# Recurrence units one step further apart, and a last stage in blocks of 384, 384 and 256 columns

### What does this kernel compute?

```python
h = rmsnorm(x, g_mix)
p = h @ w_in                       # lru_x, lru_gate, sc_b, sc_c, sc_v, gate_lru, gate_sc
# A: recurrence
xc = causal_dwconv(lru_x, lru_conv_w) + lru_conv_b          # 4 taps
r = sigmoid(xc @ w_a + b_a); i = sigmoid(xc @ w_x + b_x)    # block-diagonal
log_a = -8 * softplus(-lam) * r
h_t = exp(log_a) * h_{t-1} + sqrt(1 - exp(2 * log_a)) * (i * xc)
y_lru = (gelu(lru_gate) * h_t) @ lru_w_out
# B: short gated convolution
y_sc = (sc_b * causal_dwconv(sc_c * sc_v, sc_conv_w)) @ sc_w_out
x = x + (sigmoid(gate_lru) * y_lru + sigmoid(gate_sc) * y_sc) @ w_o
u = causal_dwconv(rmsnorm(x, g_ffn) @ ffn_w_up, ffn_conv_w) # 3 taps
x = x + (silu(u_gate) * u_val) @ ffn_w_down
out = rmsnorm(x, g_final)
```

### What was edited?

In the recurrence: unit i's slot on TensorE now holds the projection of unit i + 3 (unit 0 holds 2 and 3), into three buffers `ab`. ScalarE begins the convolution of unit i + 2 late in unit i. VectorE's order is turned round: it scans unit i - 1, puts one tap of unit i + 1 at each of three places, and narrows at the end of unit i. `rr` is one buffer, the scan writes over its input. ScalarE makes both exps before the second gate's tanh (units 0 to 23); the second gate of units 22 and 23 has banks of its own. Half of the scaling of the projection weights moves from ScalarE to VectorE. The window's norm factors are spread by four products of a broadcast column with the identity. Two weight slots are exchanged.

In the last stage: blocks of 384, 384 and 256 columns in place of four of 256; eight banks opened before the last gate is there, in place of six; the sum over channels by a product with a matrix of ones that leaves it on every partition, the last channel's square added by a second product into the same bank; the factor by ScalarE's log and exp; norms of an earlier block one at a time between the additions; of the last block four of the 16 norms by GpSimd and ScalarE. In the last feed-forward unit both taps of the gate half come first.

```diff
-TB = 4
-TBW = 256
-FSTAT_AT, FCAST_AT = 4, 8
+FBLK = ((0, 384), (384, 384), (768, 256))
+TB = 3
+FSTAT_AT = 2
+NTAIL = 4
...
-        plan[8 * w - 2][1].append(("rs", w, 0))
-        plan[8 * w - 2][2].append(("rs", w, 1))
+        plan[8 * w - 3][2].append(("rs", w, 0))
+        plan[8 * w - 2][0].insert(0, ("rs", w, 1))
...
+def lx_units(i):
+
+    return [2, 3] if i == 0 else [i + 3] if i + 3 < NU else []
...
-        ab = [at("ab%d" % i, [128, 1027], F32, R_D + 4128 * i) for i in range(2)]
-        xc = [at("xc%d" % i, [128, 1024], F32, R_D + 8256 + 4096 * i) for i in range(2)]
-        rr = [at("rr%d" % i, [128, 1024], F32, R_D + 16448 + 4096 * i) for i in range(2)]
-        ii = [at("ii%d" % i, [128, 1024], F32, R_D + 24640 + 4096 * i) for i in range(2)]
-        xcb = at("xcb", [128, 1024], BF16, R_D + 32832)
+        ab = [at("ab%d" % i, [128, 1027], F32, R_D + 4128 * i) for i in range(3)]
+        xc = [at("xc%d" % i, [128, 1024], F32, R_D + 12384 + 4096 * i) for i in range(2)]
+        rr = at("rr", [128, 1024], F32, R_D + 20576)
+        ii = [at("ii%d" % i, [128, 1024], F32, R_D + 24672 + 4096 * i) for i in range(2)]
+        xcb = at("xcb", [128, 1024], BF16, R_D + O_DG)
...
+                    for b in range(4):
+                        s0 = 88 + 4 * p[2] + b
+                        last = pe.matmul(ps[:, bk, 128 * b:128 * (b + 1)], lhsT=sm[:, s0:s0 + 1].to_broadcast([128, 128]),
+                                         rhs=identf[:, :], start=True, stop=True)
...
+                if gate_bank(i, 1) == 4:
+                    pe.wait_ge(tanh_done, 2 * i + 1)
+                else:
+                    pe.wait_ge(z_done, 24)
+                    pe.wait_ge(tanh_done, 2 * i)
                 gate_matmul(i, 1)
                 for p in PLAN[i][1]:
                     piece(p)
...
-                if i + 2 < NU:
-                    lx_project(i + 2)
+                for u in lx_units(i):
+                    lx_project(u)
...
+        def up_taps(u):
+
+            return ((0, 0), (1, 0), (0, 1), (1, 1)) if u == NFC - 1 else ((0, 0), (0, 1), (1, 0), (1, 1))
...
+            def fin_sum(tb):
+
+                w = FBLK[tb][1]
+                pe.wait_ge(facc_done, (KC - 2) * (tb + 1))
+                if tb == 0:
+                    pe.wait_ge(fin_added, 8)
+                elif tb >= 2:
+                    pe.wait_ge(fin_done, KC * (tb - 1))
+                pe.matmul(ps[:, 6 + tb % 2, 0:w], lhsT=onesf[:, :], rhs=facc[tb % 2][:, 0:w], start=True, stop=False)
+                pe.wait_ge(fsq_done, KC * (tb + 1))
+                pe.matmul(ps[:, 6 + tb % 2, 0:w], lhsT=onesf[:, :], rhs=fsq[(KC * tb + KC - 1) % 4][:, 0:w],
+                          start=False, stop=True).then_inc(result, 1)
...
+            for m in range(8):
+                if m >= 2:
+                    pe.wait_ge(acc_out, 8 * NGRP - (1 if m < 5 else 0))
...
+                if which == 0:
+                    if i >= 1:
+                        act.wait_ge(u_done, i)
+                    dst = rr
+                else:
+                    if i >= 2:
+                        act.wait_ge(scan_done, i - 1)
+                        act.wait_ge(state_done, min(i - 1, NPRE))
+                        if i - 2 >= 16:
+                            act.wait_ge(hh_done, min(i - 17, 8))
+                    dst = ii[i % 2]
...
+            def decay(i):
+                c = i % 8
+                act.wait_ge(tanh_done, 2 * i + 1)
+                act.wait_ge(tap_done, 3 * i + 3)
+                if i < NPRE:
+                    act.wait_ge(lh_out, i + 1)
+                act.activation(out=ab[i % 3][:, 0:1024], in_=rr[:, :], func=AF.Exp, scale=sm[:, 8 + c:9 + c],
+                               bias=sm[:, 8 + c:9 + c]).then_inc(a_done, 1)
+                act.activation(out=rr[:, :], in_=rr[:, :], func=AF.Exp, scale=sm[:, c:c + 1],
+                               bias=sm[:, c:c + 1]).then_inc(a2_done, 1)
+
             for i in range(NU):
-                q, c = i % 2, i % 8
                 gate_tanh(i, 0)
-                if i >= 1:
+                if i == 0:
+                    xc_start(1)
+                else:
                     for p in PLAN[i - 1][2]:
                         read_piece(p)
                 if acc_place(i, 0) is not None:
                     sc_acc(acc_place(i, 0))
-                if i + 1 < NU:
-                    xc_start(i + 1)
-                gate_tanh(i, 1)
+                if i < NPRE:
+                    decay(i)
...
                 for p in PLAN[i][0]:
                     read_piece(p)
+                gate_tanh(i, 1)
                 if acc_place(i, 1) is not None:
                     sc_acc(acc_place(i, 1))
-                act.wait_ge(tanh_done, 2 * i + 1)
-                act.wait_ge(tap_done, 3 * i + 3)
-                if i < NPRE:
-                    act.wait_ge(lh_out, i + 1)
-                act.activation(out=ab[q][:, 0:1024], in_=rr[q][:, :], func=AF.Exp, scale=sm[:, 8 + c:9 + c],
-                               bias=sm[:, 8 + c:9 + c]).then_inc(a_done, 1)
-                act.activation(out=rr[q][:, :], in_=rr[q][:, :], func=AF.Exp, scale=sm[:, c:c + 1],
-                               bias=sm[:, c:c + 1]).then_inc(a2_done, 1)
+                if i >= NPRE:
+                    decay(i)
+                if i == 0:
+                    tile_squares(9)
+                if i in (5, 13):
+                    tile_squares(10 + i)
                 act.wait_ge(a2_done, i + 1)
...
+                if 1 <= i < NU - 2:
+                    xc_start(i + 2)
...
+            def fin_root(tb):
+
+                w, bk = FBLK[tb][1], 6 + tb % 2
                 act.wait_ge(result, RESULT_NO[("fst", tb)])
-                if tb >= 1:
-                    act.wait_ge(frs_done, tb)
-                act.activation(out=sm[:, 80:82], in_=ps[:, 6, 0:2], func=AF.Sqrt, scale=1.0 / D,
-                               bias=sm[:, 72:73]).then_inc(frms_done, 1)
+                ln = ps[:, bk, 0:w] if tb < TB - 1 else rsb[:, :]
+                act.activation(out=ln, in_=ps[:, bk, 0:w], func=AF.Ln, scale=1.0 / D,
+                               bias=sm[:, 72:73]).then_inc(fln_done, 1)
+                act.wait_ge(fln_done, tb + 1)
+                act.activation(out=ps[:, bk, 0:w], in_=ln, func=AF.Exp, scale=-0.5).then_inc(frs_done, 1)
...
+            fin_root(TB - 1)
+            act.wait_ge(frs_done, TB)
+            act.activation(out=rsb[:, :], in_=rsb[:, :], func=AF.Exp, scale=-0.5).then_inc(rsb_done, 1)
+            for i in range(NTAIL):
+                k = KC - NTAIL + i
+                act.wait_ge(ptail_done, i + 1)
+                act.activation(out=fin_cols(TB - 1, k), in_=fin_cols(TB - 1, k), func=AF.Copy,
+                               scale=colp(P_G3 + k)).then_inc(atail_done, 1)
...
+            def scale_weights(h):
+
+                dve.wait_ge(wst_in[h % 2], 16 * (h // 2 + 1))
+                for k in range(8):
+                    kk = 8 * (h % 2) + k
+                    dve.tensor_scalar(out=wlx[:, h // 2, kk, :], in0=wst[h % 2][:, k, :], scalar1=colp(P_G1 + kk),
+                                      scalar2=None, op0=ALU.mult).then_inc(w_scaled_v, 1)
+
+            def scan(i):
+                q, k, c = i % 2, i // 8, i % 8
+                dve.wait_ge(u_done, i + 1)
+                dve.wait_ge(a_done, i + 1)
+                if k >= 1:
+                    dve.wait_ge(state_done, i - 7)
+                dst = ii[q][:, :] if k < NWIN else hs[q][:, 2:W]
+                dve.tensor_tensor_scan(out=dst, data0=ab[i % 3][:, 0:1024], data1=ii[q][:, :],
+                                       initial=sm[:, 16 + c:17 + c], op0=ALU.mult, op1=ALU.add).then_inc(scan_done, 1)
...
             for i in range(NU):
-                q, k, c = i % 2, i // 8, i % 8
+                q = i % 2
+                if i >= 1:
+                    scan(i - 1)
+                if i == 1:
+                    lx_scale(2)
+                    keep_state(0)
+                    scale_weights(5)
+                if i + 1 < NU:
+                    conv_tap(i + 1, 0)
+                if i >= 2:
+                    keep_state(i - 1)
+                if i in (0, 2, 3):
+                    scale_weights(4 + i)
                 if i >= 1:
                     for p in PLAN[i - 1][2]:
                         read_piece(p)
-                if i in (6, 14):
-                    window_diag((i + 2) // 8, 0)
-                if i + 1 < NPRE:
-                    lx_scale(i + 1)
-
                 for p in PLAN[i][0]:
                     read_piece(p)
-                if i + 1 < NU:
-                    conv(i + 1)
-                for p in PLAN[i][1]:
-                    read_piece(p)
+                if 1 <= i < NU - 2:
+                    lx_scale(i + 2)
                 dve.wait_ge(tanh_done, 2 * i + 2)
                 dve.scalar_tensor_tensor(out=ii[q][:, :], in0=ii[q][:, :], scalar=1.0, in1=xc[q][:, :],
```

(156 more changed lines are left out.)

179 lines of the change are left out of this document (71 added, 108 removed).

### What does the profiler show before the change?

How to read it: one execution, slowest core, us unless ns; L and a number is a source line. 1 busy time by engine, 2 the same in 40 slices (tenths; PEclk the granted TensorE clock), 3 DMA queues, 4 the chain that set the end, 5 groups by cost and what they waited for, 6 DMA issues and landing times.

```text
span 2001.3 us, 30574 instructions; the slowest of 8 cores (1994.4 to 2001.3 us)
## 1 busy us (share of the span) xinstructions
PE 1882.6 (94%) x11714; PEld 1148.3 (57%) x11714; DVE 1075.7 (54%) x1207; ACT 768.5 (38%) x879; POOL 112.4 (6%) x192
## 2 busy tenths in 40 slices
PE   0898998998989999999999999999999999999986
PEld 0444454454556666666666656556565565655666
DVE  5768788887762111112465453654536545365447
ACT  5489778667882001101223313122131221312243
POOL 0000000000000000000000000000000000000035
PEclk9898999999999999999999999999999999999998
DMA  9955945227546554456664526445364453644504
GB/s 268 264 157 135 189 118 108 30 32 117 74 66 114 81 79 69 64 77 88 134 123 78 85 48 100 76 72 85 49 99 78 71 85 51 98 78 70 85 1 169
DMA packets 42287, 193.65 MB, mean 97 GB/s; under 512 B 4000, under 2 KB 18592, under 8 KB 22944
## 3 DMA queue, kind: packets, MB, share of 16 engines
q0 software_dynamic: 18432, 132.65, 42.5%
q1 hardware_dynamic: 23712, 59.05, 9.6%
HBM read 315.94 MB, written 8.39 MB: 162 GB/s over the span
## 4 chain that ended last, share of the span: by engine, by line
PE 73%; DVE 10%; ACT 6%; DMA 5%; issue 4%; SPq 0%; DVEq 0%; ACTq 0%; POOL 0%; POOLq 0%
PE ps L628 30%; PE ps L392 17%; PE ps L648 12%; PE ps L581 4%; PE ps L430 3%; PE ps L467 3%; DVE xc L1056 3%; PE ps L675 2%; DMA wox<-w_o 2%; DVE rr L1148 2%; DVE ii L1141 1%; DMA xm<-xmT 1%; DMA xT<-xpT 1%; DMA xf<-xpT 1%; DVE ab L1036 1%
## 5 line engine op out<-in xcount | busy, mean ns | idle before, releaser
L628 PE MATMUL ps<-h2T,slab 128*128 128x342 bf16 x4128 | 600.6, 307 | 0.0
L628 PEld LDWEIGHTS ps<-h2T,slab 128*128 128x128 bf16 x4128 | 399.9, 97 | 200.5 <-issue 2.9
L430 PE MATMUL ps<-hT,slab 128*128 128x342 bf16 (+1 forms) x1456 | 236.0, 318 | 22.0 <-ACT sb_c L769 11.2
L648 PE MATMUL ps<-gated,slab 128*128 128x512 bf16 x1152 | 250.1, 379 | 0.0
L392 PE MATMUL ps<-hT,slab 128*128 128x342 bf16 x1536 | 230.5, 308 | 0.0
L1266 DVE TENSOR_TENSOR xr<-ps,xr 128x1024 f32<-128x1024 f32 x144 | 172.1, 1218 | 98.5 <-PE ps L648 98.2
L1233 DVE SCALAR_TENSOR_TENSOR acv<-upv,par_s,acv 128x1024 f32<-128x1024 f32 x88 | 112.7, 1280 | 196.0 <-ACT acv L940 196.0
L430 PEld LDWEIGHTS ps<-hT,slab 128*128 128x128 bf16 x1456 | 145.6, 101 | 111.7 <-issue 28.3
L392 PEld LDWEIGHTS ps<-hT,slab 128*128 128x128 bf16 x1536 | 149.5, 97 | 75.8
L648 PEld LDWEIGHTS ps<-gated,slab 128*128 128x128 bf16 x1152 | 112.7, 98 | 134.7
L1233 DVE SCALAR_TENSOR_TENSOR acg<-upg,par_s,acg 128x1024 f32<-128x1024 f32 x88 | 112.7, 1281 | 117.1 <-ACT acg L940 117.1
(11 more groups left out here) (134 smaller groups left out, 1853.4 us busy)
## 6 DMA issues: line engine op xcount, KB each, us to landing
slab<-w_up POOLq DMA_DIRECT2D x44, 1024.0 KB, 10.2
slab<-w_inp POOLq DMA_DIRECT2D x36, 1024.0 KB, 11.6
slab<-w_dn POOLq DMA_DIRECT2D x22, 1024.0 KB, 10.7
xt<-xw SPq DMA_DIRECT2D x16, 1024.0 KB, 5.6
xm<-xmT SPq DMA_DIRECT2D x16, 514.0 KB, 14.3
xs<-xmT SPq DMA_DIRECT2D x48, 171.0 KB, 5.6
xf<-xpT SPq DMA_DIRECT2D x16, 512.0 KB, 19.6
wst<-w_lx SPq DMA_DIRECT2D x8, 1024.0 KB, 17.2
```

The lines of the kernel that those rows point to most:

```text
L430: last = pe.matmul(ps[:, bk, 0:c1 - c0], lhsT=wv[:, k, w0:w0 + 128], rhs=hT[:, k, c0:c1], start=(k == 0), stop=(k == KC - 1))
L628: last = pe.matmul(ps[:, 3 * wi + g, 0:GW], lhsT=wv[:, k, wi * 128:wi * 128 + 128], rhs=h2T[:, g, k, :], start=(k == 0), stop=(k == KC - 1))
L648: last = pe.matmul(ps[:, d0 + nb, :], lhsT=wd[cl // 2][:, cl % 2, m * 128:(m + 1) * 128], rhs=gated[H % 2][:, cl, nb * 512:(nb + 1) * 512] ...
```

### How fast was the old version?

| | |
|---|---|
| time, median of 3 runs (range) | 2000.59 us (1999.82 to 2001.35) |
| profiled execution, its own time | 2002.89 us |
| its span (core 4, the slowest) | 2001.3 us |
| spans of the 8 cores | 1994.4 to 2001.3 us |
| busy: TensorE / VectorE / ScalarE / GpSimd | 1882.6 / 1075.7 / 768.5 / 112.4 us |
| mean granted TensorE clock, core 4 | 0.985 |
| 150 to 200 us: TensorE / VectorE / ScalarE busy, clock | 44.21 / 40.14 / 46.58 us, 0.90 |
| 300 to 350 us: the same | 44.36 / 40.59 / 41.95 us, 1.00 |
| 550 to 600 us: the same | 44.59 / 33.02 / 41.29 us, 0.93 |
| 1700 to 1800 us: TensorE busy, clock | 100.00 us, 1.00 |
| 1975 to 1990 us: TensorE / VectorE busy, clock | 9.93 / 11.40 us, 0.91 |
| 1990 to 2001 us: the same | 1.19 / 6.41 us, 0.50 |

### What was expected?

The prediction took TensorE to bound nearly the whole kernel, with gains only where it idles or runs at half clock. Recurrence 24, end 10 and last gate 3 us sum to 37 us, so 1964 us, range 1949 to 1986.

### What happened to the run time?

The edit hardly moved the run time (-0.27%).

Against the kernel before, the changed one takes 0.9973 of the time (95% interval 0.9962 to 0.9983), that is 5.4 us of 2000 us less (3.4 to 7.6); the medians of undisturbed executions are 1994.8 and 2000.0 us. The forecast of 1964 us, 36 us less, missed by 31 us. (A minority of executions, in which the cores of one die run at a lower clock, is left out everywhere.)

A forecast was written before the change was run, and what follows sets the result against it.

The forecast's parts named there:

- nearly the whole kernel is bound by TensorE, and that only its idle stretches can be won: Whole kernel: TensorE busy 1882.6 of 2001.3 us; gains only where it idles or runs at half clock.
- the third buffer and the earlier start take away VectorE's wait for ScalarE and the gate's wait for the tanh: Recurrence: VectorE's 41.2 us wait for ScalarE should go; the second gate's tanh wait, 20.7 us, comes from VectorE being behind.
- I take back 20 us of idle time, and 4 us of clock: Recurrence, 100 to 600 us: of TensorE's 39.1 us idle, 20 us won, plus 4 us from stretches at 0.90 and 0.93 clock.
- the prediction's own warning: Recurrence: late VectorE narrowing stops TensorE's next unit, 1.5 us in each of 32 units, 48 us lost, 2016 us; slower 0.05.
- The end, "10 us less": After TensorE's last product: addition about 1 us, sum, log and exp 4, norms 4.7, store 3; 13 us replaces 22.6.
- The last gate's wait and tap order, "3 us less": Last stage: the last gate's 3.7 us wait is covered by two more banks and the tap order, 3 us less.

The follow-up runs named there:

- changed, two loads held back: Changed kernel, the two window 2 loads right behind those unit 5 waits for held back until window 1's first projection is done; 0.9961 of the kernel before.
- changed without both: Changed kernel without the transposed input loads of windows 1 and 2 and without the loads of their last input tile; 0.9858 of the kernel before.

### Why was the prediction wrong?

**Main cause.** The recurrence works in 32 units, numbered from 0, eight for each window of 1024 positions. Of units 1 to 22, the two in which TensorE makes the first projection of window 1 or 2 gave back 15.7 us of the 19.2 us by which the twenty others became faster (20.0 and 16.7 us as units 6 and 14 before, 26.6 and 25.8 us as units 5 and 13 after). TensorE waits there for transposed input whose buffer it has itself just freed. In unit 5 the two transfers take 20 and 24 us, and the faster order leaves about 14. With the loads of that input left out, the changed kernel took 21 us less (0.9869 of the kernel before), of which 16.7 are in the recurrence and 3.1 at the very end for another reason (below). The kernel before, with the same loads left out, took 2.2 us less. What one sees as a saved wait in the kernel before was also the time in which these transfers ran.

**That nearly the whole kernel is bound by TensorE, and that only its idle stretches can be won: right.** From the merge to the last stage's first product it is 1319.8 and 1319.7 us.

**That the third buffer and the earlier start take away VectorE's wait for ScalarE and the gate's wait for the tanh: right in the mechanism.** 41.2 us fell to 2.4, 20.7 to 0.7.

**"I take back 20 us of idle time, and 4 us of clock": the step that failed.** The forecast had the recurrence 24 us shorter; it went from 472.1 to 474.4 us. Of the 26.3 us missing, 16.7 came back when the loads of the transposed input were left out. The sum looked only at the waits of the kernel before and not at what would become the next bound. A row for it was in the profile: TensorE already waited 1.1 us for the transposed input in unit 6, with the DMA engines busy throughout that stretch (share 1.01 from 200 to 250 us), which says that this transfer had no slack left there. For the next window, in unit 14, no wait showed it beforehand. The clock followed the waits: a granted mean of 0.86 from 200 to 250 us (0.97 before) and 0.93 from 300 to 350 (1.00 before).

A smaller part was in the prediction's own warning that VectorE, which now narrows the convolution's output at the end of a unit, would stop TensorE's next unit: waits for the narrowed input rose from 2.8 to 19.3 us, 3.4 us ahead of unit 23 and 5.0 and 4.8 us ahead of units 30 and 31. From unit 29 on TensorE has no projection left to fill the time. Unit 0 took over one projection and is 6.9 us longer; units 23 to 30 have one less and are still 2.9 us longer, so 9.8 us went missing. The waits for the narrowed input in that stretch rose from 1.6 to 10.9 us, which is about that much. No run took this away alone, so this part is read from waits and not shown by a run.

A second transfer was made worse by the order on ScalarE: the input tile that it squares for the window's norm factor now stands ahead of the root. With the two loads of that tile left out, the changed kernel took 10 us less; unit 13 fell from 25.8 to 17.3 us, unit 5 stayed at 25.1. In unit 13 the absence of either transfer was enough, so its 11 us can't be split between them. The Trainium skill (DMA: Bandwidth & Descriptors, Queues, rings and completion order) says that a DMA engine takes turns between its queues, a packet at a time; the traces agree so far as removing one of the two, which are issued by different engines, made the other land earlier: without the transposed input the tiles took 8.2 and 5.9 us from issue to landing in place of 15.7 and 14.9, and without the tile the transposed input of unit 13 took 17.2 in place of 18.9.

**The end, "10 us less": a start mis-read and a term left out.** The forecast took TensorE's last product to be over at 1978.7 us. That is where the chain of waits left TensorE for VectorE; TensorE's timeline before has the products running on to 1983.9:

```profile
1977.67 6.28 PE L675 MATMUL ps<-gated,slab 128*128 128x256 bf16 x56
```

The stretch behind the last product was thus 17.4 us and not 22.6. The terms of the 13 us forecast for it were near: the last addition, the sum and the factor (1 and 4 us) took 3.7, from the last product's end at 1976.8 us to the first norm at 1980.5, and the 12 norms (4.7) took 4.8, as the chain that ended last shows after:

```profile
1977.23 0.73 POOL facc L1443
1977.97 0.24 issue
1978.21 0.67 PE ps L694 x2
1978.88 0.45 PE ps L696 x2
...
1979.41 0.48 ACT rsb L1000
...
1979.97 0.40 ACT ps L1003
...
1980.53 0.48 DVE xr L1368
...
1981.41 3.92 DVE xr L1368 x10
```

The store (3 us) took 4.1: the stretches of 1 us show the DMA engines full until 1989.4 us, 4.1 us after the last norm at 1985.3 (us, length, four engines busy, clock, DMA share, GB/s):

```profile
1988.00:1989.00 1.00, 0.00 (x0) 0.00 (x0) 0.00 (x0) 0.00 (x0) 0.00 (x0) 0.50 1.03 349
1989.00:1990.00 1.00, 0.00 (x0) 0.00 (x0) 0.00 (x0) 0.00 (x0) 0.00 (x0) 0.50 0.35 115
1990.00:1991.00 1.00, 0.00 (x0) 0.00 (x0) 0.00 (x0) 0.00 (x0) 0.00 (x0) 0.50 0.00 0
```

Behind it came 3.1 us for which the forecast had no term. GpSimd, to which the change gives four of the last norms, closes with a drain. It ends at 1992.99 us, 9.32 us behind GpSimd's last tensor operation, while the stores were drained at 1989.93. In the kernel before, GpSimd's last tensor operation ended at 1987.41 us, and its drain, 9.32 us later, was over 4.4 us before the stores. GpSimd's drain after, then before (ns three times, start us):

```profile
L220 POOLq DRAIN  x1: 11844/11844/11844, 1981.1 to 1981.1; - x1
```

```profile
L212 POOLq DRAIN  x1: 10069/10069/10069, 1986.7 to 1986.7; - x1
```

**The last gate's wait and tap order, "3 us less": under-sized.** The stage from its first to its last product fell by 6.0 us, of which the gate's wait is 2.4 (3.7 to 1.3). With the clock at 1.00 from 1925 to 1950 us (0.93 before, about 1.7 us) and no 1.1 us wait for `acv`, some 5 of the 6 us are accounted for. Altogether the last stage with what follows gave 6.0 + 3.7 - 3.1 = 6.6 us of 13, and the kernel before with the last stage's change alone took 7.2 us less.

### What carries over to other kernels?

Before a wait is counted as won, ask what ran in its shadow: a transfer whose buffer is freed by the work that goes ahead of its first use has a slack that shrinks with every microsecond saved. A wait of 1 us for a transfer, with the DMA engines busy throughout, can be a bound that has just been reached. An engine that gets the last work of a kernel must also close behind it, so look in the profile for how long its closing drain takes. And the place where a chain of waits leaves an engine isn't where that engine stops; ask its timeline for its last instruction.

### What did the runs show of the hardware?

GpSimd ends its program with a drain. It starts beside GpSimd's last tensor operations. On each of the eight cores of five kernels it ended 9.32 us behind the last of them, and on each core of the three kernels without the transposed input 5.56 us behind it. Slowest core of each profile, in us:

```
kernel                                   GpSimd's last   its drain   behind it   stores    GpSimd's
                                         operation ends  ends                    drained   next
before                                   1987.41         1996.73     9.32        2001.13   2001.16
last stage's change alone                1980.42         1989.74     9.32        1986.63   1989.79
changed                                  1983.67         1992.99     9.32        1989.93   1993.04
changed without the last tile            1973.51         1982.83     9.32        1979.76   1982.88
changed, two loads held back             1985.23         1994.55     9.32        1991.44   1994.59
before without the transposed input      1984.43         1990.00     5.56        1998.12   1998.15
changed without the transposed input     1966.24         1971.80     5.56        1972.60   1972.63
changed without both                     1969.68         1975.24     5.56        1975.91   1975.94
```

Where the drain ends behind the stores, GpSimd's next instruction waits for it, and the kernel's end with it: 3.1 us in four kernels, 0.03 us in the other four. So these 3.1 us are a cost of putting norms on GpSimd at the end. As an estimate from these rows: with all 16 norms on VectorE (four more of 0.39 us), the stores would be drained 1.6 us later, at about 1991.5 us, and GpSimd's drain, 9.3 us behind its last addition at 1978.0, would be over at about 1987.3, so that the kernel would end some 1.5 us earlier. No run tried it.

Why the drain takes 9.32 us in some kernels and 5.56 us in others stays open. The three with 5.56 us have in common that GpSimd issues 120 loads in place of 128; holding two loads back or leaving out loads that SyncE issues left it at 9.32.
